# Rows gathered further ahead, one doubled weight piece fewer, and copies spread differently, in a two-layer backbone with a routed expert stage

## The diff under test

The rows of h go into four buffers and are issued three blocks ahead, at the head of GpSimd's work on a block; the results wait in four buffers instead of two; pieces 0 and 1 are doubled, piece 2 is not; the 176 copies are spread anew: fewer in layer 0's attention, none at the last three loads of its merge nor at the dense stage's loads 6 and 7, four at loads 8 to 19 and two at 20 to 23 (three at each from 6 on before), 11 instead of 12 at four loads of layer 1, which leaves copies for the loads after these.

```diff
-ND = 3
+ND = 2
+NHR = 4
+NY = 4
...
     def rows_t(b):
-        pe.wait_ge(K.ldh[b % 2], b)
+        pe.wait_ge(K.ldh[b % NHR], b)
...
-        if b >= 2:
-            dve.wait_ge(K.scat, b - 2)
+        if b >= NY:
+            dve.wait_ge(K.scat, b - NY)
...
                 for m in range(12):
                     slab1(12 * hp + 8 + m)
-                    cast(1)
+                    if m % 3:
+                        cast(1)
         else:
             for j in range(2, 6):
                 ring(l, j)
-                cast(12)
+                cast(11)
         for j in range(6, 30):
             ring(l, j)
-            cast(1)
+            if l == 1 or j < 27:
+                cast(1)
...
-            if job >= 6:
-                cast(3)
+            if job >= 8:
+                cast(4 if job < 20 else 2)
...
     def rows(b):
-        if b >= 2:
-            pool.wait_ge(K.htp, b - 2)
+        if b >= NHR:
+            pool.wait_ge(K.htp, b - NHR)
...
-    rows(0)
-    rows(1)
+    for b in range(NHR - 1):
+        rows(b)
...
     for b in range(NB):
+        if b + NHR - 1 < NB:
+            rows(b + NHR - 1)
         if b + 1 < NB:
             for i in range(ND):
                 weights(b + 1, i)
-        if 1 <= b < NB - 1:
-            rows(b + 1)
         if b >= 1:
             scatter(b - 1)
...
-        woff = [...] + [hoff + i * 12288 for i in range(3)]
+        woff = [...] + [hoff + i * 12288 for i in range(ND)]
+        x0 = hoff + ND * 12288
...
-        K.hrow = [nc.alloc_sbuf_tensor_at(f"s_hr{i}", [128, 1024], BF16, offset=hrowoff + i * 2048) for i in range(2)]
+        K.hrow = [nc.alloc_sbuf_tensor_at(f"s_hr{i}", [128, 1024], BF16, offset=(hrowoff + i * 2048 if i < 2 else x0 + (i - 2) * 2048)) for i in range(NHR)]
...
-        K.yst = [sdrs, K.t1w]
+        K.yst = [sdrs, K.t1w] + [nc.alloc_sbuf_tensor_at(f"s_ys{i}", [128, 1024], F32, offset=hoff + 28672 + i * 4096) for i in range(2)]
```

More of the change, by code:

```diff
@@ L493, in rows_t @@
         for k in range(8):
-            ins = t.transpose(out=K.ptb[1][:, k * 128:(k + 1) * 128], in_=K.hrow[b % 2][:, k * 128:(k + 1) * 128], identity=K.identb[:])
+            ins = t.transpose(out=K.ptb[1][:, k * 128:(k + 1) * 128], in_=K.hrow[b % NHR][:, k * 128:(k + 1) * 128], identity=K.identb[:])
         ins.then_inc(K.htp.sem, K.htp.tick(b))
@@ L1093, in evac @@
             dve.wait_ge(K.rbev, "nf", 1)
-        if b >= 2:
-            dve.wait_ge(K.scat, b - 2)
+        if b >= NY:
+            dve.wait_ge(K.scat, b - NY)
         for h in range(2):
-            ins = v.scalar_tensor_tensor(out=K.yst[b % 2][:, h * 512:(h + 1) * 512], in0=K.accs[h][:, :], scalar=K.sprob[:, b:b + 1], in1=K.abc[:, h * 512:(h + 1) * 512],
+            ins = v.scalar_tensor_tensor(out=K.yst[b % NY][:, h * 512:(h + 1) * 512], in0=K.accs[h][:, :], scalar=K.sprob[:, b:b + 1], in1=K.abc[:, h * 512:(h + 1) * 512],
                                          op0=ALU.mult, op1=ALU.mult)
@@ L1211, in rows @@
     def rows(b):
-        if b >= 2:
-            pool.wait_ge(K.htp, b - 2)
-        p.indirect_dma_start(out=K.hrow[b % 2][:], out_offset=None, in_=K.hx_d, in_offset=bass.IndirectOffsetOnAxis(ap=K.gidx[:, b:b + 1], axis=0),
-                             bounds_check=bnd, oob_is_err=False).then_inc(K.ldh[b % 2].sem, K.ldh[b % 2].tick(b))
+        if b >= NHR:
+            pool.wait_ge(K.htp, b - NHR)
+        p.indirect_dma_start(out=K.hrow[b % NHR][:], out_offset=None, in_=K.hx_d, in_offset=bass.IndirectOffsetOnAxis(ap=K.gidx[:, b:b + 1], axis=0),
+                             bounds_check=bnd, oob_is_err=False).then_inc(K.ldh[b % NHR].sem, K.ldh[b % NHR].tick(b))
     def weights(b, i):
@@ L1236, in scatter @@
             pool.wait_ge(K.rt, "sidx")
-        p.indirect_dma_start(out=K.xk_d, out_offset=bass.IndirectOffsetOnAxis(ap=K.sidx[:, b:b + 1], axis=0), in_=K.yst[b % 2][:], in_offset=None,
+        p.indirect_dma_start(out=K.xk_d, out_offset=bass.IndirectOffsetOnAxis(ap=K.sidx[:, b:b + 1], axis=0), in_=K.yst[b % NY][:], in_offset=None,
                              bounds_check=bnd, oob_is_err=True, compute_op=ALU.add).then_inc(K.scat.sem, K.scat.tick(b))
@@ L1313, in sp_program @@
     sp.wait_all(K.ldhx)
-    sp.wait_ge(K.ldh[1], 1)
+    for i in range(NHR - 1):
+        sp.wait_ge(K.ldh[i], i)
     for i in range(NP, NP + ND):
@@ L1467, in emit @@
                 K.sil_t = [A.take(f"sil{i}", [128, 512], F32) for i in range(2)]
-        woff = [base + i * 12288 for i in range(5)] + [xoff + i * 12288 for i in range(6)] + [hoff + i * 12288 for i in range(3)]
+        woff = [base + i * 12288 for i in range(5)] + [xoff + i * 12288 for i in range(6)] + [hoff + i * 12288 for i in range(ND)]
+        x0 = hoff + ND * 12288
         hrowoff = woff[4] + 12288
@@ L1527, in emit @@
         K.ldxb = K.ldw1
-        K.ldh = [sig(f"ldh{i}", 16) for i in range(2)]
+        K.ldh = [sig(f"ldh{i}", 16) for i in range(NHR)]
         K.stx = [sig(f"stx{i}", 16) for i in range(2)]
```

## The program it belongs to

```python
def reference(x, c, ctx, ...):            # BATCH 8, SEQ 2048, D_MODEL 1024, CTX_LEN 256
    for l in range(DEPTH):                # DEPTH 2
        last = l == DEPTH - 1
        ...                               # adaLN modulation from w_ada[l]
        h = modulate(x, norm_mix[l], sh1, sc1)
        q, k, v, bg, cg, u = split_proj(h @ w_in[l])
        y_attn = neighbourhood_attention(...)      # 8 heads, 8 x 16 window and context keys
        y_conv = short_conv(u, bg, cg, w_conv[l])
        x = x + g1 * merge_branches(h, y_attn, y_conv, w_attn_out[l], w_conv_out[l], w_gate[l], b_gate[l], w_out[l])
        h = modulate(x, norm_ffn[l], sh2, sc2)
        if l % 2 == 0:
            y = swiglu(h, w_ffn_gate[0], w_ffn_up[0], w_ffn_down[0])     # D_FF 2816, context rows too
        else:
            y = moe_swiglu(h, w_router[0], w_exp_gate[0], w_exp_up[0], w_exp_down[0])   # top 2 of 8 experts
        x = x + g2 * y[:, :s_lat]
    return rmsnorm(x, norm_final)
```

## Baseline

| | |
|---|---|
| time, median of 3 | 4106.78 us (4104.61 to 4169.85) |
| profiled execution, its own time | 4092.04 us |
| its span, slowest core (core 1) | 4090.9 us |
| spans of the 8 cores | 4009.4 to 4090.9 us |
| TensorE busy | 3331.6 us, 81% |
| VectorE, ScalarE, GpSimd busy | 37%, 30%, 17% |
| mean granted clock, core 1 | 0.915 |
| queue of GpSimd (q0) | 412.11 MB, 56.0% of 16 engines |

### Its profile

One profiled execution on the slowest core, in us unless ns is written; L12 is line 12 of the kernel. 1 busy time (PEld: TensorE's weight loads), 2 busy tenths in 40 slices (PEclk: granted clock), 3 DMA queues, 4 the chain that ended last, 5 costly groups with the idle time before them and its releaser, 6 DMA issues.

```text
span 4090.9 us, 59492 instructions; the slowest of 8 cores (4009.4 to 4090.9 us)
## 1 busy us (share of the span) xinstructions
PE 3331.6 (81%) x19945; PEld 1688.4 (41%) x19945; DVE 1520.1 (37%) x2887; ACT 1210.0 (30%) x2850; POOL 692.3 (17%) x822
## 2 busy tenths in 40 slices
PE   1488889889799996588899995987688696969894
PEld 1244544344344543245444454443233343434342
DVE  0366654434444453466664454111111111111112
ACT  0655542223411111644442242222122121212223
POOL 0011100000010100000000000433233242423341
PEclk9999999999899997689999995998898898989897
DMA  9399994775299995278873446143752616163415
GB/s 199 71 127 123 124 118 69 107 114 103 47 128 120 122 116 81 44 98 102 97 94 60 83 121 240 39 133 130 231 182 73 231 36 223 29 231 82 174 32 175
DMA packets 114773, 481.78 MB, mean 118 GB/s; under 512 B 56432, under 2 KB 58352, under 8 KB 91952
## 3 DMA queue, kind: packets, MB, share of 16 engines
q0 software_dynamic: 98400, 412.11, 56.0%
q1 hardware_dynamic: 14928, 61.66, 4.4%
q10 hardware_dynamic: 1152, 4.19, 0.3%
HBM read 1166.20 MB, written 180.36 MB: 329 GB/s over the span
## 4 chain that ended last, share of the span: by engine, by line
PE 70%; DMA 13%; issue 5%; DVE 4%; ACT 4%; another core or an unknown queue 3%; POOL 1%; DVEq 0%; ACTq 0%; SPq 0%; POOLq 0%
PE psbig L164 30%; PE psbig L511 14%; PE psbig L530 8%; DMA s_hr<-htok,s_gidx 7%; PE psbig L325 4%; PE ptb L294 3%; DMA s_wada<-wada 2%; PE psbig L312 2%; PE psbig L314 2%; PE psbig L277 2%; PE psbig L317 1%; PE psbig L174 1%; ACT s_hT L580 1%; ACT s_sq L559 1%
## 5 line engine op out<-in xcount | busy, mean ns | idle before, releaser
L511 PE MATMUL psbig<-s_w,s_hb 128*128 128x512 bf16 x3432 | 825.9, 384 | 1.4 <-ACT s_hb L733 1.4
L1106 DVE TENSOR_TENSOR s_ab<-s_sl,psbig 128x256 bf16<-128x256 f32 x429 | 180.5, 421 | 1247.4 <-ACT s_sl L747 1186.7
L164 PE MATMUL psbig<-s_hT,s_rm 128*128 128x512 bf16 (+1 forms) x2624 | 589.6, 378 | 23.0 <-DMA s_rm<-wmix 9.1
L1228 POOL DMA_INDIRECT s_w<-wexpb,s_widx x418 | 415.2, 993 | 939.1 <-PE psbig L530 819.1
L511 PEld LDWEIGHTS psbig<-s_w,s_hb 128*128 128x128 bf16 x3432 | 340.5, 99 | 422.0 <-issue 29.7
L530 PE MATMUL psbig<-s_w,s_at 128*128 128x512 bf16 x1716 | 453.2, 388 | 0.3
L747 ACT ACTIVATE s_sl<-psbig 128x256 f32<-128x256 f32 x429 | 165.0, 385 | 896.5 <-PE psbig L511 731.9
L164 PEld LDWEIGHTS psbig<-s_hT,s_rm 128*128 128x128 bf16 x2624 | 259.8, 100 | 312.3 <-issue 66.2
L164 PE MATMUL psbig<-s_hT,s_rf 128*128 128x512 bf16 (+1 forms) x1760 | 352.1, 361 | 9.5 <-DMA s_rf<-wffn 7.9
L1151 POOL DMA_DIRECT2D s_rm<-wmix x48 | 29.9, 624 | 1439.7 <-PE psbig L164 764.0
L658 ACT ACTIVATE s_Pb<-psbig,s_nmx 128x768 bf16<-128x768 f32 (+1 forms) x272 | 238.2, 876 | 75.9 <-DVE s_nmx L882 43.3
(11 more groups left out here) (179 smaller groups left out, 3573.3 us busy)
## 6 DMA issues: line engine op xcount, KB each, us to landing
wexpb<-wexp POOLq DMA_DIRECT2D x176, 768.0 KB, 41.6
s_rm<-wmix POOLq DMA_DIRECT2D x56, 768.0 KB, 7.5
s_w<-wexpb SPq DMA_DIRECT2D x14, 1536.0 KB, 14.4
s_rf<-wffn POOLq DMA_DIRECT2D x18, 768.0 KB, 25.4
s_wada<-wada POOLq DMA_DIRECT2D x12, 1024.0 KB, 22.9
s_rwa<-wadaL POOLq DMA_DIRECT2D x48, 256.0 KB, 25.2
s_xT<-xT SPq DMA_DIRECT2D x8, 1024.0 KB, 60.5
out<-s_ob SPq DMA_DIRECT2D x16, 512.0 KB, 12.2
```

What stands on the lines that cost most here:

```text
L164: ins = t.matmul(bank[:, :n], lhsT=lhs(i), rhs=rhs(i), start=(i == 0), stop=(i == k - 1))
L511: ins = t.matmul(K.banks[s % 3][:, :], lhsT=K.hbT[b % 2][:, k * 128:(k + 1) * 128], rhs=w[:, k, :], start=(k == 0), stop=(k == 7))
L1106: v.tensor_tensor(out=K.eact[s % 3][:], in0=K.esil[s % 3][:], in1=K.banks[s % 3][:, 256:512], op=ALU.mult).then_inc(K.eab.sem, K.eab.tick(s))
L1228: p.indirect_dma_start(out=K.W[loc(i, b)][:], out_offset=None, in_=K.wb_d, in_offset=bass.IndirectOffsetOnAxis(ap=K.widx[:, b * NP + i:b * ...
```

## Measured

Faster: a run takes 4.2% less time than it did.

The kernel after takes 3929.45 us (median of 3 runs, 3926.03 to 3940.23) where the one before took 4106.78: ratio 0.9577, 95% interval 0.9534 to 0.9620. In some executions the cores of one die or of both run at a lower granted clock and take some per cent longer; the ratios, and the times of the experiments, leave these executions out. In the two profiled executions the slowest core, core 1 in both, went from 4090.9 to 3939.2 us.

What follows compares the result with a forecast made beforehand. Expert-stage TensorE was held by row gathers queued behind weight pieces; afterwards the weights decide, and the queues nearly fill the dense stage. 4107 - 155 + 40 + 20 - 15 = 3997 us, taken as 4003; range 3935 to 4065.

Steps and rivals of the forecast that it cites:

- the gain of the expert stage: Expert stage: waits for rows of 223 us shrink to 65 us of waits, so some 155 us less.
- The rows no longer wait, the weights decide, and some 65 us of 223 us of waiting are left: Expert stage: rows issued three blocks ahead don't wait; about 9 us of waiting stays at each of seven expert changes, where 32 were.
- TensorE waits for one thing: Expert stage, kernel before: where rows are gathered, TensorE waits only for their transposes, 223.1 us in 15 waits; weights cost none.
- Two pieces doubled instead of three leave 13 loads at a change instead of 14, some 5 us less each time: Expert changes: the queue moves 13 pieces instead of 14, about 5.2 us each, in about 67 us.
- The new spread costs 40 us in the dense stage and 20 in layer 1: Dense stage: four more copies ahead of the last load group, 40 us more; layer 1 merge: a copy beside every load, 20.
- The way to a smaller gain that the prediction feared: Dense stage and merge queue-bound, losing 110 us; 75 us of weight waits stay; 4055 us. Within 2% 0.28, slower 0.04.
- 15 us less in layer 0's attention: Layer 0's attention: sixteen copies fewer take off about 15 us, where adaLN weights came late.

## Review

### Why the prediction was wrong

The main cause of the measured outcome is that the gather of a block's rows no longer stands in GpSimd's queue behind the weight pieces of a new expert. With this alone done in the kernel before (rows issued two blocks ahead into the same two buffers) the expert stage of core 1 fell from 1483.6 to 1294.5 us, and the kernel to 0.952 of its time. The prediction named this cause, and the direction; it was wrong in size, 104 us forecast and 177 measured, and the time fell 6 us below its range. The step that failed is the gain of the expert stage, put at 155 us and measured at 222.

Point by point:

- *The rows no longer wait, the weights decide, and some 65 us of 223 us of waiting are left.* Right. TensorE's waits for rows went from 223.1 us to none, waits for weights from none to 58.8 us on core 1 (33 to 59 on the eight cores, 46 in the mean). At a change of expert the queue still runs at up to 394 GB/s. That the gather is held by what stands ahead of it was shown from the other side too: with the scatter issued ahead of it core 1's TensorE waited for rows in 37 blocks instead of 15 and the kernel took 1.0275 of its time. In the kernel before a gather was issued at 2720.7 us, and until 2734.1 us its queue started only the 12 KB packets of the three weight pieces ahead of it, and packets of 4 bytes. The Trainium skill ("DMA: Bandwidth & Descriptors", section "Two DMAs through the same engine are not ordered") says that in one queue of one DMA engine descriptors start in order; this trace agrees.
- *So some 155 us less in the expert stage.* This is the step that failed: the term was 222 us on core 1, 205 in the mean of the eight cores. It was taken as the change in waits for rows and weights, 223 less 65, and that difference came out at 164. Two other things were put at nothing. First, after a long wait TensorE restarts at a lower granted clock: eight matmuls took 3.19 us behind a wait of 12 us, at a clock of 0.50 to 0.55, and 1.89 elsewhere. With the long waits gone the stage's mean clock rose from 0.91 to 0.99 and the same 6310 matmuls were busy 22 us less. Second, "TensorE waits for one thing" was not so on core 1, which sets the time: it also waited 37 us for VectorE's product behind late Silus, about 1.2 us a block, and these waits fell to 1 us. They stayed at 38 us with early rows alone, and fell to nothing when the third weight piece was no longer doubled.
- *Two pieces doubled instead of three leave 13 loads at a change instead of 14, some 5 us less each time.* The number of loads is right, but it is not how the edit paid. With early rows and three doubled pieces core 1 waited 38 us for weights, with two doubled pieces 50 us, and in the mean of the eight cores 46 and 47 us, so the waits for weights didn't fall. Core 1's stage fell by 43 us, from 1294.5 to 1251.9, of which 38 are the waits for products; in the mean it fell by 14 us, of which 10 are those waits.
- *The new spread costs 40 us in the dense stage and 20 in layer 1.* The mechanism was right and the size low: 55.5 and 15.6 us by the traces of before and after, 53 and 30 against the kernel after with the old spread. Waits for dense weights rose from 17.5 to 66.8 us. The count was low too: ahead of the last group's loads there are five more copies, not four. With the old spread put back into the kernel after it took 3861.43 us, 0.9473 of the kernel before. The way to a smaller gain that the prediction feared, 110 us lost to the copies and 75 us of waits for weights, did not come: these were 71 and 59 us.
- *15 us less in layer 0's attention.* Too much for core 1: the dense stage began 3.3 us earlier, and the waits for adaLN weights that I had meant to recover were 10.3 us in all. In the mean of the eight cores it began 14.1 us earlier. In one kernel with the old spread core 1 reached it at 1039.5 us and in another at 1061.9, so the difference of one core says little here.

The sum with what was measured on core 1: -3.3 + 55.5 + 15.6 - 222.2 + 2.8 = -151.6 us, which is the difference of the two profiled spans. The medians of the timed runs differ by 177, as the profiled execution of before was 15 us under its median and that of after 11 us over. In part the errors cancelled: the gain was 67 us too low, and against it the cost of the copies was 11 us too low and the gain in layer 0 was 12 us too high.

What the third doubled piece has to do with the late Silus can be read from the traces in part. GpSimd issues its transfers at the start of a block in a row, six of them with three doubled pieces and five with two. The Silu of the block's fifth piece comes at the end of this row, and on the cores where it is late it mostly begins 0.7 to 1.2 us after the last of these issues has ended, whether that is the scatter, the gather or a weight piece. With six issues and the scatter or the gather last, most late ones on cores 1 and 3 were 2.5 to 2.6 us late, and TensorE waited. With five issues it was still late in most blocks on two to four cores, but by 1.1 to 1.5 us in the median, and TensorE hardly waited. So what counts about the third piece is most likely that it makes the row one issue longer; no run changed the length of the row alone. The scatter's moment (issued 1.3 us earlier, waits of 33 us remained) and the number of result buffers (two instead of four, 1 us) are ruled out.

What stays open is why a Silu should start late beside GpSimd's issues at all, and why only on some cores. In each execution those with a delay of over 1 us in most blocks are of one die, cores 1 and 3 in the kernel before, cores 5 and 7 in two of the later ones. The profile mostly names no releaser where the wait is long.

### What to carry to other kernels

A small transfer that gates the next block should be issued ahead of every large one of its queue, not only "in time": here TensorE waited 223 us for gathers that stood behind a few 1.5 MB pieces, and issuing them two blocks ahead needed no further buffer. When a long wait is removed, count the slow matmuls after each such wait with it (22 us here), and look at the slowest core's smaller waits too: they were 37 us here, and nearly nothing on six of the eight cores. And look at a change that bundles several edits stage by stage: here the new spread of the copies took back about 70 us of what the rest gained, and the two further row buffers and two further result buffers did nothing.

### What the hardware showed that I had not expected

- An accumulating scatter of 128 rows (0.5 MB) directly ahead of a gather of 128 rows delayed it so that TensorE waited in every block without a load, 0.7 to 3.4 us on core 1 and 2.6 to 5.2 us on core 6, at a DMA that was otherwise nearly idle.
- Late starts of ScalarE's Silu, 2.6 us behind the matmuls that it reads, once a block, about 1 us after the last of six GpSimd issues in a row, on two of eight cores that run the same program: the block took 31.46 us on core 1 with them and 30.22 us on core 6 without.
- A queue that is nearly full gives little warning. At 97% DMA in the dense stage TensorE still waited only 17.5 us; one copy more beside each of twelve loads raised this to 66.8 us, though the stage had only two copies more in all (56 for 54).
